# Decoder layer on 8 cores: the first loads of x cut in four, the first weight panel on ScalarE's queue, the square sum one step later

## The chip, the cores and the metric

The kernel runs on 8 cores of one Trainium2 chip, once per core with the same program and different data. Its time is the device time of the slowest core, in microseconds (us). A core has TensorE (PE, matrix products), VectorE (DVE), ScalarE (ACT), GpSimd (POOL) and the sync engine (SP), which here only issues transfers. 16 DMA engines per core move the data.

## The reference

One layer of a decoder on 512 tokens of width 1024. Cut to what matters here:

```python
hn = _rmsnorm(h, g_pre_mix[l])           # h * rsqrt(mean(h*h) + eps) * gain
proj = hn @ w_in[l]                      # all projections of three head groups
...
o_nsa = _nsa(...)                        # sparse attention: compressed, selected, windowed keys
o_dil = _dilated(...)                    # dilated window attention
o_hg  = _hgrn2(hq, hf, hi, hg, ...)      # gated linear recurrence
mix = jnp.concatenate([o_nsa, o_dil, o_hg], axis=-1) @ w_out[l]
h = h + _rmsnorm(mix, g_post_mix[l])
u = jnp.square(jax.nn.relu(_rmsnorm(h, g_pre_mlp[l]) @ w_up[l]))
h = h + _rmsnorm(u @ w_down[l], g_post_mlp[l])
gate = jax.nn.sigmoid(_rmsnorm(h, g_ple[l]) @ w_ple_gate[l])
h = h + (p[l] @ w_ple_proj[l]) * gate
```

All of it is float32.

## The kernel before

Each core owns 64 of the 512 tokens for its outputs, but needs keys, values and recurrent state of all tokens up to its own, so it computes those projections for 512 tokens by itself. No core waits for another.

**Weights** come as 59 panels (`wst`), each 128 partitions by 2048 float32 (1 MB, 8 KB a row), in the order in which TensorE uses them. SP issues their loads in a fixed order into a ring of 9 slots, and later into 6 more; `load(n)` first waits until the panel that held the slot has been used. Panel 0 is `P_HF` (forget gates), panel 1 `P_KCV` (keys and values that get compressed), 2 to 4 are `P_HQ`, `P_HG`, `P_GT`, panel 5 is `P_HI`, panel 11 `P_K`.

**Split products.** The projections over 512 tokens are taken in three passes: x times its gain and the weights are each split into a high part (`Xhi`, first half of `W0`/`W1`, rounded by ScalarE) and a low part (`Xlo`, second half, subtracted by VectorE), and `three` multiplies high by high, low by high, high by low. So each arriving piece of x or of a split panel passes ScalarE, then VectorE, then TensorE.

**The start.** x comes transposed as 8 tiles `xt[k]` of 128 channels by 512 tokens (256 KB, 2 KB a row). SP issues the 8 tiles and, mixed with them, panel 0 in four quarters (256 KB each, 2 KB a row), then panel 1 whole. ScalarE's loop over k rounds tile k (L382), on even k also a quarter of panel 0 (L386), and for k < 4 squares the tile (L378, `square`). VectorE subtracts (L596, L601). TensorE first runs 42 filler passes (L876), then per k two products of three matmuls (L832, L833, L834 in `three`), 48 in all. ScalarE then squares tiles 4 to 7 and rounds panel 1 in quarters (L395); VectorE subtracts these quarters (L606). GpSimd adds the squares of the tiles up, one after the other, into `XSUM` (L329). `square(k)` for k >= 4 waits for the add that frees its buffer.

**The square sum.** For x's norm one matmul with ones (L892) sums `XSUM` over the channels. Its wait is for all seven adds (`sq_added`). It stands in the middle of the first half of panel 1's job (24 matmuls into bank 6), before tile k = 4; the second half is `rows_job` (24 matmuls into bank 7). From this sum a chain runs: ScalarE takes logarithm and exponential (L399, L400) to get `R` = 1/rms, VectorE scales panel 0's products by it (L591), works on the gates (L615 to L625), and only then subtracts for `P_HI` (`lo`, L585), which ScalarE has rounded (L368).

**After it** TensorE does the own tokens' jobs of panels 2 to 4 (L864), then `tile_pair(P_HI, 0)` (L832 to L834 with 256 columns), which waits for `ready(P_HI)` and for the scaled panel 0. L870 turns the own results and needs what ScalarE copies out at L413 and L415.

The order on each engine is the order in which the code is written; nothing is scheduled later.

Of the kernel before, what the change touches and what calls it, by code (L numbers as in the profile page):

```python
# [17 lines left out]
P = 128  # L18
NCORES = 8
SEQ, DM, DFF, PLE = 512, 1024, 4096, 256  # L20
# [3 lines left out]
KT = DM // P  # L24
# [39 lines left out]

FIRST_IN = (P_OUT,) + tuple(P_OUT + SLOTS + n for n in range(1, 6))
NBUF = 2
MIX_ORDER = (6, 7, 0, 1, 2, 3, 4, 5)

TILES = (0, 1, 4, 5, 2, 3, 6, 7)
# [47 lines left out]
def build(nc, xt, xo, pt, wst, gpre, gvec, gpost, pos, w2, ctab, lmask, cst, out):  # L117
# [3 lines left out]
    with ctx:  # L121
# [3 lines left out]
        def sem(name):  # L125
            return ctx.enter_context(nc.semaphore(name))
# [108 lines left out]
        XO, gpost_s = view(aR, 512), [view(aX2, 512), gpost_late]  # L235

        raw_in = [sem(f"raw_in{n}") for n in range(SLOTS + EXTRA)]
        w0_in = [sem(f"w0_in{n}") for n in range(4)]
        xt_in = [sem(f"xt_in{k}") for k in range(KT)]
        names = ("act_seq ad_done b_ready c2_ev c2_mm ch_done ch_mm ch_sig cmp_ev cmp_in const_in cs_arg cs_exp cs_mm cs_p "  # L240
                 "ct_done dec_done dpv_done dve_seq dvt_mm g_sig gain_in gate_mm gate_sig h_done h_rms h_sq half_done "
                 "hgo_ev hgo_mm hgo_sq hgt_ev hi_done hi_first hi_part ht_mm hx hy kd_done kdec_in kk_done kt_ev kt_mm "
# [33 lines left out]
        @block.sync  # L276
        def _(sp):
            def load(n):
                s = slot_of[n]
                if before[n] is not None:  # L280

                    if before[n] in SPLIT:
                        sp.wait_ge(S["lo_done"], SPLIT.index(before[n]) + 1)
                    else:
                        sp.wait_ge(S["w_used"], before[n] + 1)
                elif s >= SLOTS:

                    sp.wait_ge(*((S["hgo_mm"], 1), (S["w_used"], P_D0 + 1), (S["w_used"], P_D0 + 1), (S["s_mm"], 7), (S["s_ev"], 7), (S["pv_done"], 5))[s - SLOTS])
                sp.dma_start(ring[s][:, 0:width(n)], wst[n, :, 0:width(n)]).then_inc(raw_in[s], 16)

            for k in range(KT):
                sp.dma_start(XT[:, k, :], xt[k]).then_inc(xt_in[k], 16)  # L292
                if k % 2 == 0:
                    c = slice(k * 256, (k + 2) * 256)
                    sp.dma_start(ring[0][:, c], wst[0, :, c]).then_inc(w0_in[k // 2], 16)
            load(P_KCV)
            sp.dma_start(consts, cst).then_inc(S["const_in"], 16)
            for n in range(P_KCV + 1, FIRST_IN[-1]):
                if n == P_K:

                    sp.wait_ge(S["cmp_in"], 8 * 16)
                load(n)
                if n == FIRST_IN[0]:

                    for a in range(2):
                        sp.dma_start(gpost_s[a], gpost[:, a, :]).then_inc(S["late_in"], 16)

            sp.dma_start(XO, xo).then_inc(S["late_in"], 16)
            load(FIRST_IN[-1])
            for n in range(FIRST_IN[-1] + 1, N_PANELS):  # L310
                load(n)
            for q in range(2):
                c = slice(q * 256, (q + 1) * 256)
                sp.wait_ge(S["o_done"], q + 1)
                sp.dma_start(out[:, c], G[:, c]).then_inc(S["out_sent"], 16)
            sp.wait_ge(S["out_sent"], 32)
# [36 lines left out]
        def _(act):  # L353
# [14 lines left out]
                nc.scalar.activation(w_hi(n, 0, PAN), ring[s], ACT.Copy).then_inc(S["hi_done"], 1)  # L368

            act.dma_start(gpre_s, gpre).then_inc(S["gain_in"], 16)  # L370
            act.wait_ge(S["ones_set"], 1)
            nc.scalar.activation(st[:, 59:60], eps[:, 0:1], ACT.Sqrt)
            act.wait_ge(S["gain_in"], 16)
# [4 lines left out]
                nc.scalar.activation(SQX[:, k % 4, :], XT[:, k, :], ACT.Square).then_inc(S["x_sq"], 1)  # L378

            for k in range(KT):  # L380
                act.wait_ge(xt_in[k], 16)
                nc.scalar.activation(Xhi[:, k, :], XT[:, k, :], ACT.Copy, scale=gpre_s[:, k:k + 1]).then_inc(S["x_hi"], 1)  # L382
                if k % 2 == 0:
                    c = slice(k * 256, (k + 2) * 256)
                    act.wait_ge(w0_in[k // 2], 16)
                    nc.scalar.activation(W0[:, 0, c], ring[0][:, c], ACT.Copy).then_inc(S["hi_done" if k == 6 else "hi_first"], 1)  # L386
                if k < 4:
                    square(k)
            for k in range(4, KT):
                square(k)  # L390

            act.wait_ge(raw_in[slot_of[P_KCV]], fill_of[P_KCV])
            for q in range(4):
                c = slice(q * 512, (q + 1) * 512)
                nc.scalar.activation(w_hi(P_KCV, c.start, c.stop), ring[slot_of[P_KCV]][:, c],  # L395
                                     ACT.Copy).then_inc(S["hi_done" if q == 3 else "hi_part"], 1)
# [425 lines left out]
        def _(pe):  # L822
# [63 lines left out]
            for k in range(KT):  # L886
                if k % 2 == 0:
                    pe.wait_ge(*((S["lo_part"], k // 2 + 1) if k < 6 else (S["lo_done"], 2)))
                if k == 4:

                    pe.wait_ge(S["sq_added"], KT - 1)
                    mm(bank[4][:, :], ones, XSUM, start=True, stop=True).then_inc(S["r_mm"], 1)  # L892
                ins = three(bank[6][:, :], W(P_KCV, k * 256, k * 256 + P), X(k, 0, SEQ), k == 0, k == KT - 1)
            ins.then_inc(S["half_done"], 1)
            rows_job(P_KCV, P, bank[7][:, :]).then_inc(S["w_used"], 1)

            pe.wait_ge(S["x_own"], 1)
# [443 lines left out]
```

## Time and profile before

| | |
|---|---|
| median of 2 runs | 241.17 us (240.85 to 241.5) |
| the profiled execution, its own time | 241.21 us |
| its span on the slowest core (core 1) | 239.4 us |
| spans of the eight cores | 236.5 to 239.4 us |
| PE, ACT, DVE, POOL busy on that core | 92%, 34%, 34%, 8% |
| DMA | 66.87 MB, mean 279 GB/s |

The span runs from the first to the last instruction of a core. The 1.8 us between span and time lie around the program and are not touched by anything below. Engine times in the sections below are core 1's, counted from the start of its span, where no other core is named.

### The profile page before, as it was taken

The page shows a single profiled execution, that of the slowest core. Times are in us where ns is not written, and L with a number is a line of the kernel's source. Part 1 is how long each engine was busy: PE and PEld are TensorE (multiplying, and loading weights), DVE is VectorE, ACT ScalarE, POOL GpSimd, SP SyncE. Part 2 cuts the span into 40 slices and gives each one's busy share as a digit, 9 for nine tenths or more (in the row PEclk, how much of TensorE's full clock was granted, in tenths as well). Part 3 has the DMA queues.
Part 4 walks back from the last instruction along what each step waited for, and adds up shares of the span by engine and source line. Part 5 has one row for each costly group of instructions (what it writes and reads, how often), then busy time and mean ns, then how long its engine had stood idle before and what let it go on. Part 6 is the DMA issues. An engine that isn't in the chain of part 4 may idle for free.

```text
span 239.4 us, 3581 instructions; the slowest of 8 cores (236.5 to 239.4 us)
## 1 busy us (share of the span) xinstructions
PE 220.4 (92%) x1521; PEld 141.7 (59%) x1521; DVE 82.1 (34%) x161; ACT 82.3 (34%) x136; POOL 18.7 (8%) x31
## 2 busy tenths in 40 slices
PE   8988999999989999999999999899999999647692
PEld 8865778986778797977779795234333333111220
DVE  1585589981954323225653310210100100000402
ACT  3778469474245326105612335210110200000221
POOL 1338705100000000000000000000000000000000
PEclk9999999999999999999999999999999999999799
DMA  6999999819999999980439398999999999999941
GB/s 145 239 338 327 313 313 355 245 47 281 307 335 342 338 347 353 342 316 1 178 109 312 131 328 261 289 331 333 333 339 335 346 339 352 342 352 344 341 149 44
DMA packets 11712, 66.87 MB, mean 279 GB/s; under 512 B 1584, under 2 KB 2128, under 8 KB 4272
## 3 DMA queue, kind: packets, MB, share of 16 engines
q1 hardware_dynamic: 10944, 64.21, 80.9%
q0 software_dynamic: 608, 2.43, 3.3%
q8 instruction: 12, 0.20, 0.3%
q14 instruction: 4, 0.03, 0.1%
q10 hardware_dynamic: 144, 0.00, 0.0%
HBM read 65.85 MB, written 0.26 MB: 276 GB/s over the span
## 4 chain that ended last, share of the span: by engine, by line
PE 68%; DMA 21%; DVE 5%; SPq 3%; ACT 1%; issue 1%
DMA late<-wst 16%; PE bank L1195 12%; PE bank L832 11%; PE bank L834 10%; PE bank L833 10%; PE bank L1121 8%; DMA arena<-wst 5%; PE bank L864 4%; PE bank L994 2%; SPq L292 2%; DVE arena L686 2%; PE bank L1020 2%; PE bank L947 2%; PE bank L1007 1%; PE bank L870 1%; DVE W L585 1%
## 5 line engine op out<-in xcount | busy, mean ns | idle before, releaser
L1121 PE MATMUL bank<-arena 128*64 128x512 f32 x176 | 42.2, 614 | 6.8 <-DMA arena<-wst 6.7
L832 PE MATMUL bank<-Xhi,W 128*128 128x512 f32 (+1 forms) x80 | 30.9, 386 | 1.8 <-DVE W L606 1.0
L1121 PEld LDWEIGHTS bank<-arena 128*64 128x64 f32 x176 | 11.9, 140 | 31.2 <-issue 18.8
L834 PE MATMUL bank<-Xhi,W 128*128 128x512 f32 (+1 forms) x80 | 29.4, 368 | 0.0
L833 PE MATMUL bank<-Xlo,W 128*128 128x512 f32 (+1 forms) x80 | 29.4, 367 | 0.0
L832 PE MATMUL bank<-W,Xhi 128*128 128x256 f32 x96 | 27.8, 290 | 0.0
L833 PE MATMUL bank<-W,Xhi 128*128 128x256 f32 x96 | 27.1, 283 | 0.0
L834 PE MATMUL bank<-W,Xlo 128*128 128x256 f32 x96 | 27.1, 283 | 0.0
L1195 PE MATMUL bank<-arena 128*64 128x512 f32 x112 | 25.0, 595 | 0.6 <-DVE arena L799 0.6
L832 PEld LDWEIGHTS bank<-Xhi,W 128*128 128x128 f32 x80 | 15.1, 188 | 7.4 <-DVE W L606 1.9
L832 PEld LDWEIGHTS bank<-W,Xhi 128*128 128x128 f32 x96 | 18.4, 191 | 1.3 <-issue 1.2
L788 DVE TENSOR_TENSOR arena<-bank,arena 128x512 f32<-128x512 f32 x2 | 1.4, 692 | 51.1 <-ACT arena L536 51.1
L833 PEld LDWEIGHTS bank<-W,Xhi 128*128 128x128 f32 x96 | 18.4, 192 | 0.0
L834 PEld LDWEIGHTS bank<-W,Xlo 128*128 128x128 f32 x96 | 18.4, 191 | 0.0
L834 PEld LDWEIGHTS bank<-Xhi,W 128*128 128x128 f32 x80 | 15.1, 189 | 2.6
L1195 PEld LDWEIGHTS bank<-arena 128*64 128x64 f32 x112 | 8.4, 137 | 13.8 <-issue 13.7
L833 PEld LDWEIGHTS bank<-Xlo,W 128*128 128x128 f32 x80 | 15.1, 189 | 2.4 <-issue 0.2
L585 DVE TENSOR_TENSOR W<-arena,W 128x2048 fp32r<-128x2048 f32 x6 | 13.7, 2291 | 6.9 <-ACT W L368 6.9
L536 ACT ACTIVATE arena<-bank 128x512 f32<-128x512 f32 x2 | 1.2, 597 | 34.4 <-PE bank L1121 34.4
L368 ACT ACTIVATE W<-arena 128x2048 fp32r<-128x2048 f32 x6 | 11.4, 1907 | 4.5 <-PE bank L834 3.6
L329 POOL TENSOR_TENSOR arena<-arena 128x512 f32<-128x512 f32 x7 | 10.1, 1444 | 13.6 <-ACT arena L378 13.2
L596 DVE SCALAR_TENSOR_TENSOR Xlo<-arena,Xhi 128x512 fp32r<-128x512 f32 x8 | 7.2, 905 | 6.9 <-ACT Xhi L382 6.9
(213 smaller groups left out, 266.6 us busy)
## 6 DMA issues: line engine op xcount, KB each, us to landing
arena<-wst SPq DMA_DIRECT2D x52, 1024.0 KB, 19.0
late<-wst SPq DMA_DIRECT2D x5, 1024.0 KB, 18.9
arena<-xt SPq DMA_DIRECT2D x8, 256.0 KB, 8.4
arena<-ctab POOLq DMA_DIRECT2D x1, 1424.0 KB, 13.1
arena<-wst SPq DMA_DIRECT2D x4, 256.0 KB, 8.0
arena<-arena POOLq DMA_DIRECT2D x8, 64.0 KB, 6.7
arena<-gpost SPq DMA_DIRECT2D x2, 256.0 KB, 16.1
arena<-xo SPq DMA_DIRECT2D x1, 256.0 KB, 8.8
```

The source lines that it names most:

```text
L292: sp.dma_start(XT[:, k, :], xt[k]).then_inc(xt_in[k], 16)
L329: nc.gpsimd.tensor_tensor(XSUM, SQX[:, 0, :] if k == 1 else XSUM, SQX[:, k % 4, :], ALU.add).then_inc(S["sq_added"], 1)
L368: nc.scalar.activation(w_hi(n, 0, PAN), ring[s], ACT.Copy).then_inc(S["hi_done"], 1)
L585: V2.tensor_tensor(w_lo(n, 0, PAN), ring[slot_of[n]], w_hi(n, 0, PAN).bitcast(fp32), ALU.subtract).then_inc(S["lo_done"], 1)
L596: V2.scalar_tensor_tensor(out=Xlo[:, k, :], in0=XT[:, k, :], scalar=gpre_s[:, k:k + 1], in1=Xhi[:, k, :].bitcast(fp32), op0=ALU.mult, op1= ...
L686: ins = V2.tensor_tensor(CT[b][:, 8 * mh:8 * mh + 8, k, :], src, bias, ALU.add)
L832: mm(dst, a[0], b[0], start=start, stop=False)
L833: mm(dst, a[0], b[1], start=False, stop=False)
L834: return mm(dst, a[1], b[0], start=False, stop=stop)
L864: ins = mm(dst[r, 0:w], X2[:, k, :], ring[slot_of[n]][:, k * w:(k + 1) * w], start=(k < 2), stop=(k >= KT - 2))
L1121: ins = mm(dst[half * OWN:(half + 1) * OWN, :], x, ring[slot_of[n]][:, o:o + 512], start=start, stop=stop)
L1195: ins = mm(bank[up_banks[h][b]][half * OWN:(half + 1) * OWN, :], XL[:, k, :], ring[slot_of[n]][:, c:c + 512], start=(i == 0), stop=(i == K ...
```

## The change

- x is handed over with all eight tiles side by side in a row of 16 KB per partition (`xt` is 128 by 4096), and SP loads it in four pieces: tile 0, tile 1, tiles 2 and 3, tiles 4 to 7. Their rows are 2, 2, 4 and 8 KB long.
- Panel 0 is no longer loaded by SP. ScalarE issues it in three pieces behind its load of the gain: the parts for k = 0, 1, for k = 2, 3 and for k = 4 to 7. Rows of 2, 2 and 4 KB.
- ScalarE waits only at the first tile of each piece, for x as for panel 0.
- `square(7)` moves behind the first two quarters of panel 1's rounding.
- The matmul with ones that takes the square sum moves from before k = 4 of panel 1's first half to behind that half.

```diff
+FIRST_X, FIRST_W = ((0, 1), (1, 2), (2, 4), (4, 8)), ((0, 2), (2, 4), (4, 8))
...
-            for k in range(KT):
-                sp.dma_start(XT[:, k, :], xt[k]).then_inc(xt_in[k], 16)
-                if k % 2 == 0:
-                    c = slice(k * 256, (k + 2) * 256)
-                    sp.dma_start(ring[0][:, c], wst[0, :, c]).then_inc(w0_in[k // 2], 16)
+            for a, b in FIRST_X:
+                sp.dma_start(XT[:, a:b, :].rearrange("p k t -> p (k t)"), xt[:, a * SEQ:b * SEQ]).then_inc(xt_in[a], 16)
             load(P_KCV)
...
             act.dma_start(gpre_s, gpre).then_inc(S["gain_in"], 16)
+            for a, b in FIRST_W:
+                act.dma_start(ring[0][:, a * 256:b * 256], wst[0, :, a * 256:b * 256]).then_inc(w0_in[a], 16)
...
             for k in range(KT):
-                act.wait_ge(xt_in[k], 16)
+                if k in xt_in:
+                    act.wait_ge(xt_in[k], 16)
                 nc.scalar.activation(Xhi[:, k, :], XT[:, k, :], ACT.Copy, scale=gpre_s[:, k:k + 1]).then_inc(S["x_hi"], 1)
                 if k % 2 == 0:
                     c = slice(k * 256, (k + 2) * 256)
-                    act.wait_ge(w0_in[k // 2], 16)
+                    if k in w0_in:
+                        act.wait_ge(w0_in[k], 16)
...
-            for k in range(4, KT):
+            for k in range(4, 7):
                 square(k)
 
             act.wait_ge(raw_in[slot_of[P_KCV]], fill_of[P_KCV])
             for q in range(4):
+                if q == 2:
+                    square(7)
...
-                if k == 4:
-
-                    pe.wait_ge(S["sq_added"], KT - 1)
-                    mm(bank[4][:, :], ones, XSUM, start=True, stop=True).then_inc(S["r_mm"], 1)
                 ins = three(bank[6][:, :], W(P_KCV, k * 256, k * 256 + P), X(k, 0, SEQ), k == 0, k == KT - 1)
             ins.then_inc(S["half_done"], 1)
+            pe.wait_ge(S["sq_added"], KT - 1)
+            mm(bank[4][:, :], ones, XSUM, start=True, stop=True).then_inc(S["r_mm"], 1)
             rows_job(P_KCV, P, bank[7][:, :]).then_inc(S["w_used"], 1)
```

Where instructions move, the rows below are the engine's own order (the line numbers of the changed file are up to 4 off).

ScalarE at the end of the loop over the tiles and at panel 1, before:

```order
L382 ACTIVATE Xhi<-arena 128x512 [waits xt_in4]
L386 ACTIVATE W<-arena 128x512 [waits w0_in2]
L382 ACTIVATE Xhi<-arena 128x512 [waits xt_in5]
L382 ACTIVATE Xhi<-arena 128x512 [waits xt_in6]
L386 ACTIVATE W<-arena 128x512 [waits w0_in3]
L382 ACTIVATE Xhi<-arena 128x512 [waits xt_in7]
L378 ACTIVATE arena<-arena 128x512 [waits sq_added] x4
L395 ACTIVATE W<-arena 128x512 [waits raw_in1]
L395 ACTIVATE W<-arena 128x512 x3
```

and now:

```order
L383 ACTIVATE Xhi<-arena 128x512 [waits xt_in4]
L388 ACTIVATE W<-arena 128x512 [waits w0_in4]
L383 ACTIVATE Xhi<-arena 128x512 x2
L388 ACTIVATE W<-arena 128x512
L383 ACTIVATE Xhi<-arena 128x512
L378 ACTIVATE arena<-arena 128x512 [waits sq_added] x3
L399 ACTIVATE W<-arena 128x512 [waits raw_in1]
L399 ACTIVATE W<-arena 128x512
L378 ACTIVATE arena<-arena 128x512 [waits sq_added]
L399 ACTIVATE W<-arena 128x512 x2
```

Six waits on pieces of x and panel 0 have become two, both for a whole half, and one of the four squares has moved between the quarters.

TensorE around the border between the two halves of panel 1 (bank 6 is the first half, bank 7 the second, bank 4 the square sum), before:

```order
L834 MATMUL bank6<-Xhi,W1 128x512
L892 MATMUL bank4<-arena 128x512
L832 MATMUL bank6<-Xhi,W1 128x512
L833 MATMUL bank6<-Xlo,W1 128x512
L834 MATMUL bank6<-Xhi,W1 128x512
```

and now:

```order
L838 MATMUL bank6<-Xhi,W1 128x512
L896 MATMUL bank4<-arena 128x512
L836 MATMUL bank7<-Xhi,W1 128x512
L837 MATMUL bank7<-Xlo,W1 128x512
L838 MATMUL bank7<-Xhi,W1 128x512
```

The sum stood ahead of the last 12 matmuls of the first half and now stands behind them, with the 24 of the second half after it.

## Rows read from the trace of the kernel before

**Rows 1.** The cores: span and mean granted clock.

```profile
core 1: 239.4 us, clock 0.991
```

**Rows 2.** The chain that ended last, core 1: start us, us, what.

```profile
8.30 12.38 DMA arena<-wst
...
44.81 0.28 PE bank L870 x3
...
195.86 37.21 DMA late<-wst
```

**Rows 3.** Windows: us; busy (instructions) of PE, PEld, DVE, ACT, POOL; PEclk; DMA share; GB/s.

```profile
10.00:14.00 4.00, 3.94 (x17) 2.67 (x16) 2.78 (x4) 3.51 (x7) 2.79 (x3) 1.00 0.93 289
14.00:18.00 4.00, 3.26 (x14) 2.38 (x14) 3.37 (x6) 2.70 (x5) 0.12 (x1) 1.00 1.02 325
150.00:190.00 40.00, 38.66 (x212) 14.00 (x210) 4.29 (x11) 4.41 (x11) 0.00 (x0) 1.00 0.99 330
```

**Rows 4.** Timeline of ScalarE: start us, us, instruction, and its idle time before.

```profile
3.64 0.72 ACT L382 ACTIVATE Xhi<-arena 128x512 fp32r<-128x512 f32 x1 [0.97 <-DMA arena<-gpre]
...
9.80 0.63 ACT L386 ACTIVATE W<-arena 128x512 fp32r<-128x512 f32 x1 [0.48 <-DMA arena<-wst]
...
17.17 0.72 ACT L382 ACTIVATE Xhi<-arena 128x512 fp32r<-128x512 f32 x1 [0.39 <-DMA arena<-xt]
...
17.80 2.18 ACT L378 ACTIVATE arena<-arena 128x512 f32<-128x512 f32 x4
...
20.70 2.20 ACT L395 ACTIVATE W<-arena 128x512 fp32r<-128x512 f32 x4 [0.72 <-DMA arena<-wst]
...
26.67 0.69 ACT L399 ACTIVATE arena<-bank,arena 128x512 f32<-128x512 f32 x1 [2.48 <-PE bank L892]
...
41.79 0.18 ACT L415 ACTIVATE arena<-bank 128x18 f32<-128x18 f32 x1
```

**Rows 5.** Timeline of VectorE.

```profile
14.60 0.68 DVE L601 TENSOR_TENSOR W<-arena,W 128x512 fp32r<-128x512 f32 x1
...
17.92 0.75 DVE L596 SCALAR_TENSOR_TENSOR Xlo<-arena,Xhi 128x512 fp32r<-128x512 f32 x1 [0.42 <-ACT Xhi L382]
21.36 4.69 DVE L606 TENSOR_TENSOR W<-arena,W 128x512 fp32r<-128x512 f32 x4 [2.69 <-ACT W L395]
...
34.81 2.29 DVE L585 TENSOR_TENSOR W<-arena,W 128x2048 fp32r<-128x2048 f32 x1
```

**Rows 6.** Timeline of GpSimd.

```profile
18.49 6.41 POOL L329 TENSOR_TENSOR arena<-arena 128x512 f32<-128x512 f32 x4 [4.37 <-ACT arena L378]
```

**Rows 7.** Timeline of TensorE.

```profile
8.38 0.48 PE L832 MATMUL bank<-Xhi,W 128*128 128x512 f32 x1
...
20.75 0.39 PE L834 MATMUL bank<-Xhi,W 128*128 128x512 f32 x1
...
22.11 0.50 PE L832 MATMUL bank<-Xhi,W 128*128 128x512 f32 x1 [0.96 <-DVE W L606]
...
25.51 1.13 PE L892 MATMUL bank<-arena 128*128 128x512 f32 x2
...
29.23 0.39 PE L832 MATMUL bank<-Xhi,W 128*128 128x512 f32 x1
...
34.45 0.39 PE L834 MATMUL bank<-Xhi,W 128*128 128x512 f32 x1
...
38.80 0.39 PE L832 MATMUL bank<-W,Xhi 128*128 128x256 f32 x1
```

**Rows 8.** Core 0: first matmul of P_HI on TensorE, and SP's load at 134 us.

```profile
38.09 0.39 PE L832 MATMUL bank<-W,Xhi 128*128 128x256 f32 x1
...
134.33 2.38 SPq L289 DMA_DIRECT2D arena<-wst  x2
```

**Rows 9.** Core 1: SP's same load.

```profile
135.05 2.38 SPq L289 DMA_DIRECT2D arena<-wst  x2
```

**Rows 10.** Windows of core 1 around a stretch at a lower clock.

```profile
224.00:225.00 1.00, 0.20 (x4) 0.20 (x4) 0.93 (x4) 0.00 (x0) 0.00 (x0) 1.00 1.01 352
...
226.00:227.00 1.00, 1.00 (x4) 0.37 (x4) 0.20 (x2) 0.00 (x0) 0.00 (x0) 0.50 1.01 287
```

More of the change, by code:

```diff
@@ L237, in build @@
         raw_in = [sem(f"raw_in{n}") for n in range(SLOTS + EXTRA)]
-        w0_in = [sem(f"w0_in{n}") for n in range(4)]
-        xt_in = [sem(f"xt_in{k}") for k in range(KT)]
+        w0_in = {a: sem(f"w0_in{a}") for a, _ in FIRST_W}
+        xt_in = {a: sem(f"xt_in{a}") for a, _ in FIRST_X}
         names = ("act_seq ad_done b_ready c2_ev c2_mm ch_done ch_mm ch_sig cmp_ev cmp_in const_in cs_arg cs_exp cs_mm cs_p "
@@ L1326 @@
         maps.append({
-            "xt": _np.ascontiguousarray(local.T.reshape(KT, P, SEQ)),
+            "xt": _np.ascontiguousarray(local.T.reshape(KT, P, SEQ).transpose(1, 0, 2).reshape(P, KT * SEQ)),
             "xo": _np.ascontiguousarray(folded(x[own])),
```

## The prediction, made before the change was run

> **What bounds the kernel now.** I read the spans of the cores first, then the chain of waits, then the timelines of the first 45 us engine by engine. Core 1 is the slowest with 239.4 us [rows 1]; all numbers are its own unless I name another. The chain [rows 2] ends in a long piece of weight transfers, 37.2 us that end just before the last products, so the last hundred microseconds run at the pace of the transfers. But this stream is started by the front: SP issues the load at 135.05 us only when TensorE has released a slot, and on core 0 the same load stands at 134.33 [rows 8, 9]. The first matmul of P_HI stands at 38.80 on core 1 and at 38.09 on core 0 [rows 7, 8]. A difference of 0.71 at 38 us is still 0.72 at 134 us. So between 38 and 135 us nothing waits for a clock of its own, and what the change does to the 38.80 is what it does to the stream's start, and, as the stream's length does not depend on it, to the end. I therefore have to find one time: when the first matmul of P_HI starts.
>
> Before it, TensorE begins with real work at 8.38, when the filler ends, and has the 48 matmuls of panel 0 behind it at about 21.1; panel 1 starts at 22.11, after a wait; the square sum stands at 25.51 [rows 7]. The pitch of a matmul is 0.227 us (24 from 29.23 to 34.45), so 48 of them are 10.9 and the unhindered end of panel 0 would be 19.3. That leaves 2.8 us of waits until 22.11 that better loads could win. Panel 1's start hangs on its load, for ScalarE waits 0.72 until 20.70, with all squares done [rows 4].
>
> **The change part by part.** Call T the time at which tiles 4 to 7 of x have landed. In the changed order it decides nearly everything, because ScalarE now waits there once for the whole second half.
>
> *The loads up to T.* Three of the 4 MB that come first are x and panel 0. Before, the fifth of the twelve quarter-MB loads landed at 9.80 and the twelfth at 17.17 [rows 4], 1.05 us each or 4.2 us per MB with rows of 2 KB; panel 1, 1 MB with rows of 8 KB, came 3.5 us later, at 20.70. Now the first MB (two tiles, two quarters) has the same rows and the same place: 8.75. The second, with 4 KB rows, lies between 3.5 and 4.2, say 3.85; the third takes 3.5. T = 16.1. By mean rates it is 289 GB/s at 10 to 14 us against 330 in the steady stream of 8 KB rows [rows 3]; the last 2.1 MB at 330 take 6.4, T = 15.1. No row shows 4 KB pieces from two queues side by side. The bounds are 17.2 (long rows save nothing) and 12.4 (330 GB/s from the first tile's arrival at 3.64 on, 2.9 MB). I take **15.6**, the middle of the two estimates, since both are nearer to what the rows show than the bounds.
>
> Both queues carry equal pieces, so tiles 2 and 3 and the last part of panel 0 arrive together, one third before T, at about 12.1. Two results of this: TensorE, which could take k = 2 at 8.38 + 12 x 0.227 = 11.1, gets it about 2.4 later than the arrival, at 14.5, and finishes k = 3 at 17.2, before it needs k = 4. That wait is hidden behind T. ScalarE's three added DMA issues at the start are hidden too: the filler holds TensorE until 8.38, and the first tile is rounded from 3.64 and needs 2.1 us until both its parts and panel 0's are ready (0.63, 0.63, 0.68 and hand-over). That leaves 2.6, or 0.85 for each issue; a longer one would cost what it is longer.
>
> *Behind T.* ScalarE: tile 4 is rounded (0.63 until the next can start, from 17.17 to 17.80), then the quarter of panel 0 (0.63); VectorE subtracts the tile (0.75) and the quarter (0.68) [rows 4, 5]. Tile 4 is ready at T + 0.7 + 0.8 + 0.7 and hand-over, T + 2.3. TensorE then needs 24 matmuls, 5.45: panel 0 ends at T + 7.75 = 23.35, against 21.1 before. **This is the loss:** before, the tiles 4 to 6 passed ScalarE while the last was still coming.
>
> ScalarE is done with four tiles, two quarters and three squares (9 pieces, 0.55 to 0.63 each) at T + 5.2 = 20.8, the landing of panel 1 (T + 3.5) is then covered, and its first quarter is low and high at T + 6.5 to T + 7.5. TensorE does not wait for it. GpSimd adds the last four squares from T + 4.2; they take 6.41 [rows 6] and VectorE's four subtractions beside them 4.69 instead of 4 x 0.68 [rows 5], so the last quarter is ready by T + 11.8 even if it starts a microsecond late, and TensorE wants it at T + 7.75 + 18 x 0.227 = T + 11.85. No wait, but no slack either; 0.3 if it slips. The adds end at T + 10.6, so moving square(7) costs nothing.
>
> *The sum.* The first half ends at T + 13.2 = 28.8, and the sum stands there, against 25.51: 3.3 later. From it the chain for R and the low part of P_HI takes 25.51 to 37.10, 11.6 [rows 5, 7]. TensorE's own way to P_HI was 13.3 (25.51 to 38.80) and loses the 12 matmuls that now precede the sum: 10.6. The 1.7 of slack becomes a **wait of 1.0**. P_HI starts at 28.8 + 11.6 + 0.1 = 40.5, against 38.80: **+1.7**. Written in T: T + 24.9. The later turn of the own results (44.81, its last copy at 41.79 to 41.97 [rows 2, 4]) keeps 2.84 - 1.7 = 1.1 of slack relative to TensorE, so nothing further is lost.
>
> The profiled execution took 241.21, the median 241.17, no difference to speak of. With 1.7 more, **242.9**. The break-even is T = 38.8 - 24.9 = 13.9.
>
> *A rule that speaks to the rows.* 2 KB rows ran at 289 GB/s and 8 KB rows at 330 [rows 3]. The Trainium skill, "DMA: Bandwidth & Descriptors", section Specifications, has 512 B as the least transfer for line rate, by which 2 KB rows are as good as 8 KB and only the loss is left. The same page, section Issuing engines are not separate DMA queues, says that a second issuing engine only saves issue time. The trace disagrees mildly with the first; the second no row here shows, and it would leave my sum as it is.
>
> **The rivals.**
>
> *1. The loads come much faster.* If T falls under 13.9 the kernel is faster than before. For it: only 289 GB/s moved at 10 to 14 us with the engines 93% busy, and two queues may fill gaps. Against: they are already 93% to 102% busy [rows 3]. At T = 12.4 P_HI starts at 37.3, 1.5 earlier: 239.7. The floor is TensorE itself: panel 0 ending at 19.3 gives T = 11.55, 2.3 earlier, 238.9. I give this 0.25, centre 240.0.
>
> *2. The rows save nothing.* T stays 17.2, P_HI at 42.1, 3.3 later: 244.5. This is what the rule above gives. For it: the late landings of the slowest engine may come from something that counts bytes. Against: 4.2 against 3.5 us per MB. 0.12.
>
> *3. TensorE's clock falls.* Its wait before k = 2 is 3.4 us long. Behind a stretch with matmuls for a fifth of it the granted clock went from 1.00 to 0.50 [rows 10], 2.4 to 1.2 GHz. Then the 12 matmuls of k = 2 and 3 take up to 2.7 longer, 19.9 instead of 17.2, and pass T + 2.3 = 17.9 by 2.0; panel 1's subtractions have no slack before, so 1 to 2 arrive: 244.3. 0.10.
>
> *4. The order does not bite.* The slowest core's T comes early enough that gain and loss cancel, 240.7 to 241.7. 0.10.
>
> *5. Slower by over 2%.* ScalarE's queue starved beside SP's longer rows would hold tile k = 4's quarter until panel 1 is in, at T + 3.5 instead of T + 0.7: 2.8 more, 245.6, and with 17.2 for T 247. 0.03.
>
> My own case has 0.40 and runs from 241.8 to 243.9 (T from 14.5 to 16.6). Cases of both signs hold most of the chance.
>
> **How the numbers follow.** Predicted is 242.9. The range for 8 in 10 has to take in most of rival 1 and of 2 and 3: 239.5 to 244.7. Two per cent, 4.8 us, is about what a measurement of this kernel can tell from no change. Faster by that would need more than the floor of TensorE allows (2.3), 0.02; slower by that is rival 5 and a bit, 0.04; within, 0.94.
>
> **What would show it.** In the changed profile: SP's third and fourth x load landing at about 12.1 and 15.6, seen in ScalarE's wait ahead of the fifth rounding of x, the longest of the start; TensorE idle ahead of k = 2 from 11.1 to 14.5, and panel 0's end at 23.3; no wait of ScalarE for panel 1; VectorE's L606 group again near 4.7 in total; the sum at 28.8; and a wait of 1.0 of TensorE for VectorE's low part of P_HI, which was none. From there to SP's load at 135 the distance should be the 96.25 of before (38.80 to 135.05). I am wrong if x's fourth load lands before 13.9, or if the distance of the sum to P_HI is not 11.7, or if the stream's length changes with its start.

## The result and the profile after

The changed kernel takes 244.81 us (median of 11 runs, 244.02 to 247.93) where the kernel before, run beside it, takes 241.61 (10 runs, 240.71 to 242.9). The ratio is 1.0125 with an interval of 1.0095 to 1.0155: **slower by 3.0 us**, where 1.7 were predicted. In many runs below one die ran at a lower clock than the other; these are left out of every ratio, and six of the twelve have none for that reason.

The cores come first: span and mean granted clock, as in [rows 1].

```profile
core 0: 241.6 us, clock 0.986
core 1: 237.4 us, clock 0.982
core 2: 242.4 us, clock 0.986
core 3: 238.7 us, clock 0.986
core 4: 242.6 us, clock 0.984
core 5: 236.6 us, clock 0.988
core 6: 237.6 us, clock 0.988
core 7: 243.8 us, clock 0.979
```

In this execution the spans fall into two groups. Of each pair of neighbours one core is long (0, 2, 4, 7) and one short (1, 3, 5, 6). Core 1, the slowest before at 239.4, is 2.0 us faster now. The rest is read on core 7, the slowest, with core 1 as its counterpart.

ScalarE of core 7, the timeline as in [rows 4]: start us, us, instruction, and the idle time before it.

```profile
1.17 1.42 ACTq L370 DMA_DIRECT2D arena<-wst  x3
...
8.10 0.63 ACT L388 ACTIVATE W<-arena 128x512 fp32r<-128x512 f32 x1 [3.30 <-DMA arena<-wst]
...
12.38 0.63 ACT L388 ACTIVATE W<-arena 128x512 fp32r<-128x512 f32 x1 [1.21 <-DMA arena<-wst]
...
17.10 0.72 ACT L383 ACTIVATE Xhi<-arena 128x512 fp32r<-128x512 f32 x1 [2.44 <-DMA arena<-xt]
...
20.00 0.70 ACT L383 ACTIVATE Xhi<-arena 128x512 fp32r<-128x512 f32 x1
...
22.17 1.14 ACT L399 ACTIVATE W<-arena 128x512 fp32r<-128x512 f32 x2
```

The first 2 KB-row part of panel 0 is rounded at 8.10, after a wait of 3.30. T, the landing of tiles 4 to 7, is 17.10, and the last tile is rounded 2.90 later, at 20.00; before, the last tile was rounded when it landed, at 17.17 [rows 4]. Panel 1 (L399) no longer waits for its load.

The same of core 1:

```profile
14.19 0.73 ACT L383 ACTIVATE Xhi<-arena 128x512 fp32r<-128x512 f32 x1 [1.14 <-DMA arena<-xt]
...
17.09 0.71 ACT L383 ACTIVATE Xhi<-arena 128x512 fp32r<-128x512 f32 x1
```

There T is 14.19, 2.9 us earlier. T by core, 0 to 7: 17.32, 14.19, 17.44, 13.76, 17.58, 13.91, 14.81, 17.10; the mean is 15.76.

What the DMA engines moved from 10 to 14 us, the columns of [rows 3], on core 0, then on core 1:

```profile
10.00:14.00 4.00, 3.39 (x14) 2.56 (x15) 2.57 (x4) 3.44 (x7) 2.02 (x2) 1.00 0.91 296
```

```profile
10.00:14.00 4.00, 3.19 (x14) 2.06 (x13) 2.72 (x3) 2.54 (x5) 2.25 (x3) 1.00 0.99 370
```

296 GB/s on the one neighbour, 370 on the other.

TensorE of core 7, against [rows 7]:

```profile
9.60 0.47 PE L836 MATMUL bank<-Xhi,W 128*128 128x512 f32 x1 [1.49 <-DVE W L605]
...
13.88 0.47 PE L836 MATMUL bank<-Xhi,W 128*128 128x512 f32 x1 [1.28 <-DVE W L605]
...
19.36 0.76 PE L836 MATMUL bank<-Xhi,W 128*128 128x512 f32 x1 [2.20 <-DVE W L605]
...
22.48 0.44 PE L837 MATMUL bank<-Xlo,W 128*128 128x512 f32 x1
...
31.85 1.02 PE L896 MATMUL bank<-arena 128*128 128x512 f32 x2
...
43.38 0.39 PE L836 MATMUL bank<-W,Xhi 128*128 128x256 f32 x1 [0.99 <-DVE W L589]
```

Work starts at 9.60 behind a wait (8.38 before); k = 2 starts at 13.88 and k = 4 at 19.36, each behind a wait. Seven rows from 19.36 on are 0.63 us or longer, the eighth, at 22.48, is 0.44. The sum stands at 31.85 and P_HI at 43.38, behind a wait of 0.99 for VectorE's low part. Before, they stood at 25.51 and 38.80.

The clock in those microseconds, windows of core 7 (PEclk is the third number from the right):

```profile
18.00:19.00 1.00, 0.00 (x0) 0.00 (x0) 1.00 (x2) 1.00 (x3) 0.00 (x0) 1.00 0.94 328
19.00:20.00 1.00, 0.64 (x2) 0.58 (x3) 1.00 (x3) 1.00 (x3) 0.00 (x0) 0.58 0.99 322
20.00:21.00 1.00, 1.00 (x4) 0.81 (x3) 1.00 (x2) 1.00 (x3) 0.00 (x0) 0.50 0.94 340
22.00:23.00 1.00, 1.00 (x5) 0.76 (x4) 0.18 (x1) 1.00 (x3) 0.95 (x1) 0.72 0.96 370
...
72.00:76.00 4.00, 3.28 (x30) 2.73 (x30) 1.59 (x1) 1.66 (x4) 0.57 (x1) 0.72 0.81 296
76.00:80.00 4.00, 4.00 (x17) 3.21 (x16) 2.78 (x3) 2.25 (x2) 0.00 (x0) 0.85 0.85 300
```

The granted clock goes from 1.00 to 0.50, 2.4 to 1.2 GHz, in the microsecond in which TensorE takes up k = 4 behind its wait. The seven matmuls from 19.36 to 22.48 have a pitch of 0.446 on average instead of 0.227, which is 1.5 us, of which 1.4 arrive at P_HI. Before, the clock was 1.00 from 14 to 26 us on every core. A second fall, at 72 to 80 us, stands on cores 4 and 7 alone.

At the end, the last outputs and the load of [rows 9], on SP of core 7:

```profile
141.16 2.38 SPq L290 DMA_DIRECT2D arena<-wst  x2
...
240.93 1.14 SPq L313 DMA_DIRECT2D out<-arena  x2
```

and the outputs on SP of core 1 before:

```profile
236.51 1.13 SPq L315 DMA_DIRECT2D out<-arena  x2
```

**Where the time came from**, slowest core against slowest core (core 7 now, core 1 before): the outputs start 240.93 - 236.51 = 4.42 later. P_HI starts 43.38 - 38.80 = 4.58 later. From P_HI to SP's load it is 97.78 instead of the 96.25 of [rows 7, 9], 1.53 more, the second clock fall. From the load to the outputs it is 99.77 instead of 101.46, 1.69 less. The sum is 4.42. This execution took 245.8, 1.0 more than the median, so its sizes are somewhat larger than the 3.0 that the ratio gives; the mechanisms at the front are those on which the experiments bear.

### The profile page after: what moved, and what is told of

Read it like the earlier page. It is cut to its first block, busy times and chain, and to the rows that moved or that the text cites. A ratio compares the mean times of both kernels' runs of the same rounds, so it can differ in the third digit from the quotient of the medians.

```text
span 243.8 us, 3575 instructions; the slowest of 8 cores (236.6 to 243.8 us)
## 1 busy us (share of the span) xinstructions
PE 222.2 (91%) x1521; PEld 144.3 (59%) x1521; DVE 82.7 (34%) x161; ACT 81.8 (34%) x136; POOL 19.1 (8%) x31
## 4 chain that ended last, share of the span: by engine, by line
PE 67%; DMA 19%; DVE 9%; ACT 3%; issue 1%; SPq 1%; DVEq 0%
DMA arena<-wst 13%; PE bank L1197 11%; PE bank L836 11%; PE bank L837 10%; PE bank L838 10%; PE bank L1123 9%; DMA arena<-xt 6%; PE bank L996 2%; PE bank L868 2%; DVE W L589 2%; DVE arena L690 2%; PE bank L1022 2%; PE bank L949 1%; PE bank L1009 1%; PE bank L874 1%; PE bank L1092 1%
## 5 line engine op out<-in xcount | busy, mean ns | idle before, releaser
L836 PE MATMUL bank<-Xhi,W 128*128 128x512 f32 (+1 forms) x80 | 32.0, 400 | 5.0 <-DVE W L605 5.0
L837 PE MATMUL bank<-Xlo,W 128*128 128x512 f32 (+1 forms) x80 | 30.4, 379 | 0.0
L838 PE MATMUL bank<-Xhi,W 128*128 128x512 f32 (+1 forms) x80 | 30.2, 377 | 0.0
L836 PEld LDWEIGHTS bank<-Xhi,W 128*128 128x128 f32 x80 | 15.7, 197 | 10.2 <-issue 4.4
L838 PEld LDWEIGHTS bank<-Xhi,W 128*128 128x128 f32 x80 | 15.7, 196 | 2.9
L837 PEld LDWEIGHTS bank<-Xlo,W 128*128 128x128 f32 x80 | 15.8, 198 | 2.7 <-issue 0.2
## 6 DMA issues: line engine op xcount, KB each, us to landing
arena<-wst SPq DMA_DIRECT2D x52, 1024.0 KB, 15.9
```

Of the source, the lines that this page charges most:

```text
L836: mm(dst, a[0], b[0], start=start, stop=False)
L837: mm(dst, a[0], b[1], start=False, stop=False)
L838: return mm(dst, a[1], b[0], start=False, stop=stop)
```

## The experiments

Two theories stood at first. A: the grouped second half of x costs the time (ScalarE waits once for tiles 4 to 7, so the last tile is rounded 3 us behind the landing), and the moved sum adds little. B: the moved sum, or the second queue, costs it. Later a third question came, whether the row length matters. T is read everywhere as the start of tile 4's rounding behind its wait, "last tile" as the start of tile 7's. Before, P_HI starts 21.7 us behind the last tile in the mean of the cores and 13.29 behind the sum.

**1. The loads alone.** The changed kernel with the sum and `square(7)` put back.

```diff
+                if k == 4:
+                    pe.wait_ge(S["sq_added"], KT - 1)
+                    mm(bank[4][:, :], ones, XSUM, start=True, stop=True).then_inc(S["r_mm"], 1)
...
-            for k in range(4, 7):
+            for k in range(4, KT):
```

> The changed kernel with the sum and square(7) put back: the loads alone. Loads theory (the single wait for tiles 4 to 7, which land at 14 us on one core of a pair and at 17 to 17.6 on the other, and the clock that falls in the wait): the late cores keep their shape, panel 0 ends near 26; only the 1.0 us at P_HI goes, ratio 1.007 to 1.010. Rival (the sum's move is most of the loss): ratio 1.000 to 1.003.

Measured: ratio 1.0094 (1.0056 to 1.0131), most of the loss. TensorE of core 7:

```profile
27.80 1.13 PE L894 MATMUL bank<-arena 128*128 128x512 f32 x2
...
41.07 0.39 PE L834 MATMUL bank<-W,Xhi 128*128 128x256 f32 x1
```

No wait ahead of P_HI. P_HI stands 21.5 to 21.7 behind the last tile on all eight cores. In the changed kernel it stands 21.8 to 22.1 behind it on the early cores. So on these loads the moved sum costs about 0.3 us. The reason is in the same rows: with T = 16.52 on core 7, the sum that was not moved stands at T + 11.3, where TensorE's 36 matmuls behind k = 4 alone would put it at T + 10.4; the late low parts of panel 1 hold it up.

These are the loads of the changed kernel, but neither its T nor its clock came out the same. T is 14.19 to 18.14 with a mean of 16.20, and only one pair of neighbours lies more than 0.5 apart. The clock fell on three cores, at 10.8 to 14.4 us, behind the first wait or the one ahead of k = 2, and on none behind k = 4, though core 1 waited as long there as the late cores of the changed kernel (2.20 to 3.10):

```profile
19.34 0.47 PE L834 MATMUL bank<-Xhi,W 128*128 128x512 f32 x1 [2.88 <-DVE W L603]
```

**2. The sum alone**, on the old loads. Three times.

```diff
-                if k == 4:
-                    pe.wait_ge(S["sq_added"], KT - 1)
-                    mm(bank[4][:, :], ones, XSUM, start=True, stop=True).then_inc(S["r_mm"], 1)
                 ins = three(bank[6][:, :], W(P_KCV, k * 256, k * 256 + P), X(k, 0, SEQ), k == 0, k == KT - 1)
             ins.then_inc(S["half_done"], 1)
+            pe.wait_ge(S["sq_added"], KT - 1)
+            mm(bank[4][:, :], ones, XSUM, start=True, stop=True).then_inc(S["r_mm"], 1)
...
-            for k in range(4, KT):
+            for k in range(4, 7):
...
             for q in range(4):
+                if q == 2:
+                    square(7)
```

> The kernel before with the third part alone: the square sum behind panel 1's first half, square(7) behind two quarters of panel 1. Chain theory (the sum is the start of the chain to the low part of P_HI, 11.6 us, and only 1.7 us of slack stood there): TensorE waits 1.0 us for VectorE ahead of P_HI on every core, the rest is as before, +1.0 us, ratio 1.004. Rival (the sum stands out of the way and panel 1's first half runs through): 0 to -0.5 us, ratio 0.998 to 1.000, and no wait at P_HI.

> The sum-only kernel once more, for undisturbed times. Chain theory: the trace has shown the distance from the sum to P_HI at 11.5 us on all cores (13.3 before) and P_HI about 1.1 us later in the mean, so +1.0 to 1.2 us, ratio 1.004 to 1.005. Rival (something later gives it back): ratio 0.998 to 1.001.

> The sum-only kernel for a third time, since two measurements left the time open. Chain theory: 1.0 to 1.2 us slower, ratio 1.004 to 1.005, a wait of 0.99 ahead of P_HI. Rival (given back later): 0.998 to 1.001 with the same wait.

Measured: the first and third have no ratio; the one time that counts of each is 243.02 and 242.64. The second has 1.001 (0.9951 to 1.0069), which is inconclusive: anything from 1.2 us faster to 1.7 slower. The trace is clear, core 4 of the third:

```profile
28.62 1.02 PE L894 MATMUL bank<-arena 128*128 128x512 f32 x2
...
35.06 4.10 PE L866 MATMUL bank<-arena 128*64 128x256 f32 x48
...
40.15 0.38 PE L834 MATMUL bank<-W,Xhi 128*128 128x256 f32 x1 [0.99 <-DVE W L587]
```

From the sum to P_HI it is 11.53 us instead of 13.29, and the last 0.99 of it is a wait. P_HI stands 22.5 to 22.9 behind the last tile in this trace (up to 24.3 in the other two), about 1.0 more than before, and in the mean of the cores at 39.6, 40.2 and 39.5 in the three traces against 38.46. The move costs 1.0 us or somewhat more of P_HI's start on the old loads; in the time this is not resolved.

**3. The queue alone.** The kernel before with panel 0's four quarters issued by ScalarE.

```diff
-                if k % 2 == 0:
-                    c = slice(k * 256, (k + 2) * 256)
-                    sp.dma_start(ring[0][:, c], wst[0, :, c]).then_inc(w0_in[k // 2], 16)
...
+            for q in range(4):
+                act.dma_start(ring[0][:, q * 512:(q + 1) * 512], wst[0, :, q * 512:(q + 1) * 512]).then_inc(w0_in[q], 16)
```

> The kernel before with panel 0's four quarters issued by ScalarE behind the gain, x in its eight loads of 2 KB rows on SP, eight waits as before. Queue theory (the second queue brings panel 0's first quarter late, 8 to 9 us on one core of a pair against 5.3 to 6.8 before, and sets the two cores of a pair apart): TensorE starts at 9.4 or later on four cores, ratio 1.004 or more. Row theory (long pieces are at fault, the queue is not): start at 8.4 on all cores and a ratio of 0.998 to 1.001.

Measured: 1.0001 (0.9977 to 1.0025), so the time is the same. ScalarE of core 2:

```profile
1.17 3.06 ACTq L369 DMA_DIRECT2D arena<-wst  x4
...
7.80 0.63 ACT L385 ACTIVATE W<-arena 128x512 fp32r<-128x512 f32 x1 [1.43 <-DMA arena<-wst]
...
16.73 0.71 ACT L381 ACTIVATE Xhi<-arena 128x512 fp32r<-128x512 f32 x1
```

The expected late start came (TensorE at 8.5 to 9.4, the first quarter at 7.0 to 7.9 where it was 5.26 to 6.85), the expected loss did not: the last tile is rounded at 15.9 to 17.0, at or a little before its old place (mean 16.5 against 16.8). P_HI stands 0.4 later in the mean of the cores, 38.9 against 38.46, which the time does not show. The second queue costs nothing by itself that the time shows, and theory B has lost one half.

**4. Long rows, one queue.** Kernel 1 with the pieces of panel 0 issued by SP again, each behind a piece of x. What is left of the change are the grouped order, the single waits and the long rows.

```diff
-            for a, b in FIRST_X:
+            for i, (a, b) in enumerate(FIRST_X):
                 sp.dma_start(XT[:, a:b, :].rearrange("p k t -> p (k t)"), xt[:, a * SEQ:b * SEQ]).then_inc(xt_in[a], 16)
+                if i < 3:
+                    u, v = FIRST_W[i]
+                    sp.dma_start(ring[0][:, u * 256:v * 256], wst[0, :, u * 256:v * 256]).then_inc(w0_in[u], 16)
...
-            for a, b in FIRST_W:
-                act.dma_start(ring[0][:, a * 256:b * 256], wst[0, :, a * 256:b * 256]).then_inc(w0_in[a], 16)
```

> x in four loads and panel 0 in three with the same long rows, but all from SP, in the order x 0, panel 0 k=0,1, x 1, panel 0 k=2,3, x 2-3, panel 0 k=4-7, x 4-7; the sum and square(7) as before. If the second queue sets the cores of a pair apart: the first quarter lands at 5.3 to 6.8 again, tiles 4 to 7 near 15 on all cores, ratio 0.998 to 1.004. If long rows or the single wait do it: tiles 4 to 7 at 17 on half of the cores and the clock at 0.5 behind the wait, ratio 1.007 to 1.010 as with the loads alone.

Measured: 1.0134 (1.0095 to 1.0173), the full loss without the second queue and without the moved sum. T is 13.98 to 17.82, mean 16.25; the latest P_HI stands at 43.9, and five cores show a fallen clock.

**5. Short rows, grouped.** The kernel before, all rows 2 KB as they were, one queue, with only the order and the waits of kernel 4, and ScalarE waits for each group as a whole. Twice.

```diff
-            for k in range(KT):
-                sp.dma_start(XT[:, k, :], xt[k]).then_inc(xt_in[k], 16)
-                if k % 2 == 0:
-                    c = slice(k * 256, (k + 2) * 256)
-                    sp.dma_start(ring[0][:, c], wst[0, :, c]).then_inc(w0_in[k // 2], 16)
+            for xs, qs in (((0,), (0,)), ((1,), (1,)), ((2, 3), (2, 3)), ((4, 5, 6, 7), ())):
+                for k in xs:
+                    sp.dma_start(XT[:, k, :], xt[k]).then_inc(xt_in[k], 16)
+                for q in qs:
+                    c = slice(q * 512, (q + 1) * 512)
+                    sp.dma_start(ring[0][:, c], wst[0, :, c]).then_inc(w0_in[q], 16)
...
-                act.wait_ge(xt_in[k], 16)
+                for j in {0: (0,), 1: (1,), 2: (2, 3), 4: (4, 5, 6, 7)}.get(k, ()):
+                    act.wait_ge(xt_in[j], 16)
...
-                    act.wait_ge(w0_in[k // 2], 16)
+                    for q in {0: (0,), 2: (1,), 4: (2, 3)}.get(k, ()):
+                        act.wait_ge(w0_in[q], 16)
```

> One queue, eight loads of x and four of panel 0, all with rows of 2 KB and the old layout of x, but in the order and with the waits of the one-queue kernel with long rows: ScalarE waits for tiles 2 and 3 together and for tiles 4 to 7 together. If the single wait is the loss and the rows are not: tiles 4 to 7 complete at 16 to 17.5 on all cores, P_HI at 40.6 to 42.5, ratio 1.008 to 1.014, like the long rows' 1.013. If the long rows are (they set the two cores of a pair 3 us apart): the cores lie within 1.5 us of each other, ratio 1.003 to 1.006.

> The kernel with short rows and the single waits once more for its time. Its first trace had tile 4 rounded at 15.3 to 16.9 us on seven cores and 18.1 on one, and P_HI at 39.9 to 41.5 on five, 43.1 and 44.6 on two. Wait theory: ratio 1.008 to 1.014. Row theory: 1.003 to 1.006.

Measured: the first has no ratio (one time that counts, 244.14), the second 1.0147 (1.0089 to 1.0205). The whole loss is there with the old rows. Its T is 15.19 to 17.77 with a mean of 16.2, that of the long rows 16.25: **the rows of 4 and 8 KB bring nothing at T that a trace can tell.** (The changed kernel and kernel 1, with the same loads, have means of 15.76 and 16.20, so a difference of 0.4 between single traces tells nothing.) Core 6, ScalarE, and then its windows:

```profile
17.77 0.72 ACT L384 ACTIVATE Xhi<-arena 128x512 fp32r<-128x512 f32 x1 [4.72 <-DMA arena<-xt]
```

```profile
18.00:22.00 4.00, 1.97 (x5) 1.62 (x6) 3.47 (x6) 4.00 (x8) 0.03 (x1) 0.51 0.98 326
22.00:26.00 4.00, 4.00 (x13) 3.14 (x12) 2.46 (x3) 3.98 (x8) 3.71 (x3) 0.64 0.96 307
```

ScalarE waits 4.72 us for the group, TensorE is busy for 1.97 of the next 4 us, and its clock is at 0.51 (1.2 GHz). Neither the long rows nor the second queue nor the moved sum is needed for the loss; the grouping is enough. Whether it is the order or the wait was not parted by a run: a grouped order with a wait for each tile was not run. The landings in this trace speak for the wait. The four tiles land one behind the other, on core 0 at 13.87, 14.52, 15.22 and 15.93, and the last one no later than before (16.1 in the mean of the cores against 16.8). ScalarE of core 7 in the changed kernel needs 2.90 from the start of tile 4 to that of tile 7, 1.75 from tile 5 and 1.14 from tile 6. An estimate from these: with a wait for each tile, tile 7 would be rounded at 16.6 in the mean of the cores. With the one wait it is rounded at 19.1, and in the kernel before at 16.8. By this estimate the wait makes the 2.5 us of tile 7's delay, and the order next to nothing.

**6. A finer last group.** Kernel 4 with tiles 4 to 7 in two pieces of 4 KB rows and two waits.

```diff
-FIRST_X = ((0, 1), (1, 2), (2, 4), (4, 8))
+FIRST_X = ((0, 1), (1, 2), (2, 4), (4, 6), (6, 8))
```

> The one-queue kernel with long rows, but tiles 4 to 7 of x in two loads with rows of 4 KB and a wait for each. Wait theory: tiles 4 and 5 pass ScalarE some 1.5 us before the last land, P_HI 1.5 us earlier than with one load, ratio 1.003 to 1.007. Row theory (the spread between cores is the loss, however fine the wait): late cores stay at 17 to 18 for the last tiles, ratio 1.009 to 1.013.

Measured: one time that counts, 244.6, so no ratio. P_HI stands at 39.5 to 41.5 and once at 43.0, mean 40.5, against 41.56 in kernel 4 and 38.46 before. Half a group gives back a third of the delay in the trace; the time doesn't confirm it. Core 0, ScalarE:

```profile
16.47 0.72 ACT L384 ACTIVATE Xhi<-arena 128x512 fp32r<-128x512 f32 x1 [4.01 <-DMA arena<-xt]
```

Even the first half of the group comes only at 16.47 here. Tiles 4 and 5 are issued behind all of panel 0 in this order, where tile 4 came ahead of half of it before; on this core that speaks for the order, or the size of the pieces, as a cause beside the wait.

**7. Filler against the clock fall.** The changed kernel with five small matmuls into an unused bank ahead of k = 2 and of k = 4. They compute nothing that is used. Twice.

```diff
+                if k in (2, 4):
+                    for _ in range(5):
+                        mm(bank[5][:, 0:P], ones, ones, start=True, stop=True)
                 pe.wait_ge(S["x_lo"], k + 1)
```

> The changed kernel with five filler matmuls on TensorE (ones by ones, into the bank of the warm-up) ahead of its waits for tiles 2 and 4. Clock theory: on the late cores the granted clock stays at 1.00 behind the wait, the 7 matmuls at 0.43 us run at 0.23, the late cores' P_HI is up to 1.4 us earlier, ratio 1.007 to 1.010 against 1.0125. Rival (the clock's fall costs nothing because panel 1's low parts are the bound): clock stays at 1.00 and the ratio is 1.012 to 1.014.

> The filler kernel once more for its time. In its first trace the distance from the rounding of the last tile to P_HI was 21.7 to 22.2 us on all cores, where the changed kernel's late cores have 23.3. Clock theory: ratio 1.006 to 1.009, against 1.0125 for the changed kernel. Rival (the tail gives the difference back): 1.011 to 1.013.

Measured: no time that counts in either, so no ratio. Core 0 of the second trace (span 241.3, clock 0.988): ScalarE, the window behind it, and P_HI.

```profile
17.71 0.72 ACT L383 ACTIVATE Xhi<-arena 128x512 fp32r<-128x512 f32 x1 [3.14 <-DMA arena<-xt]
...
20.68 0.71 ACT L383 ACTIVATE Xhi<-arena 128x512 fp32r<-128x512 f32 x1
```

```profile
18.00:22.00 4.00, 4.00 (x23) 3.38 (x22) 3.53 (x6) 4.00 (x8) 0.02 (x1) 1.00 0.94 307
```

```profile
42.47 0.39 PE L836 MATMUL bank<-W,Xhi 128*128 128x256 f32 x1 [0.98 <-DVE W L589]
```

T is as late as on the late cores of the changed kernel, but the clock stays at 1.00 (from 14 to 26 us on all eight), and P_HI stands 21.8 behind the last tile, where those had 23.3 to 23.4. Kernel 1, whose clock fell on no core behind k = 4, has 21.5 to 21.7 there. So the 1.4 to 1.5 us between the two groups of cores is the clock fall. Behind k = 2 and k = 4 it came on none of the 16 cores of the two filler traces and on five of the 16 of the changed kernel and kernel 1; on one core of the first filler trace it came at 12.2 us, behind a wait of 2.80 ahead of the first matmul, where no filler stands. That speaks for TensorE's idling as the cause, but the length of a wait does not decide it alone, as the 2.88 of kernel 1 shows. What the fall is worth in the time stays open.

**8. Only the later quarters on the second queue.** The kernel before, quarter 0 from SP behind tile 0, quarters 1 to 3 from ScalarE.

```diff
-                if k % 2 == 0:
-                    c = slice(k * 256, (k + 2) * 256)
-                    sp.dma_start(ring[0][:, c], wst[0, :, c]).then_inc(w0_in[k // 2], 16)
+                if k == 0:
+                    sp.dma_start(ring[0][:, 0:512], wst[0, :, 0:512]).then_inc(w0_in[0], 16)
...
+            for q in range(1, 4):
+                act.dma_start(ring[0][:, q * 512:(q + 1) * 512], wst[0, :, q * 512:(q + 1) * 512]).then_inc(w0_in[q], 16)
```

> The kernel before with the first quarter of panel 0 left on SP behind tile 0 and the other three issued by ScalarE. With all four on ScalarE the last tile of x was rounded at 15.9 to 17.0 us (15.8 to 17.6 before), but TensorE started at 8.5 to 9.4 and not at 8.3. If the late start is what took that gain back: start at 8.3, P_HI 0.3 to 0.6 us earlier than before, ratio 0.997 to 0.999. Rival (panel 1's landing is the bound, and it does not move): ratio 0.999 to 1.001.

Measured: 1.0057 (1.0023 to 1.009), slower, where no change or a small gain was expected. ScalarE of core 0, then TensorE:

```profile
9.74 0.72 ACT L383 ACTIVATE Xhi<-arena 128x512 fp32r<-128x512 f32 x1 [1.00 <-DMA arena<-xt]
...
12.13 0.72 ACT L383 ACTIVATE Xhi<-arena 128x512 fp32r<-128x512 f32 x1 [1.15 <-DMA arena<-xt]
```

```profile
14.39 0.47 PE L833 MATMUL bank<-Xhi,W 128*128 128x512 f32 x1 [1.44 <-DVE W L602]
```

Three quarters issued at once on the second queue get their share of the engines from the start, ahead of tiles 1 and 2, which SP's queue needs first: tile 1 is rounded at 8.4 to 9.98 instead of 7.0 to 7.9. Two queues give up the order of arrival that one queue holds. Three of the eight cores (1, 4, 6) also show a fallen clock between 12 and 18 us, so not all of the 0.57% need come from the arrival itself. No experiment gave a version that beats both kernels; the queue alone equals the kernel before.

## Why the prediction was right or wrong

The direction and the grouping as the cause held. T on the slowest core, the clock ahead of k = 4 and the worth of the long rows did not: 242.9 was forecast and 244.81 came, a rise of 3.0 against 1.7. As it stands 244.81 lies 0.1 above the range; with the measured ratio on the 241.17 from which the prediction started it is 244.2, inside it. P_HI missed by more than the time did. In the profiled execution, on core 7, it is 2.9 later than the forecast 40.5, a second clock fall added 1.5, and the shorter stream gave 1.7 back. That the end came out nearer than its terms is luck.

- **The grouping is the loss: shown.** Kernel 5 has nothing else of the change, and has 1.0147. That within it the wait counts and not the order rests on the estimate given there.
- **P_HI = T + 24.9: right where the clock stays.** Early cores have T + 24.8 to T + 25.3. The steps in it held too: TensorE takes k = 4 at T + 2.26 on core 7 (2.3 foretold); from the sum to P_HI it is 11.53 on all cores (11.7); the wait ahead of P_HI is 0.98 to 0.99 (1.0); ScalarE's wait for panel 1 is gone. VectorE's subtractions of panel 1 and GpSimd's adds, which [rows 5, 6] have at 4.69 and 6.41, now stand so on core 7:

```profile
22.82 5.80 DVE L610 TENSOR_TENSOR W<-arena,W 128x512 fp32r<-128x512 f32 x4 [1.02 <-ACT W L399]
```

```profile
21.30 6.76 POOL L327 TENSOR_TENSOR arena<-arena 128x512 f32<-128x512 f32 x4 [4.71 <-ACT arena L378]
```

  VectorE's group is 1.1 longer than foretold, but it is over at 28.62 = T + 11.5, in time for the T + 11.8 in the sum. `square(7)` between the quarters is not needed for that: in kernel 1, where it is put back, the group takes 5.5 to 5.6. In both kernels a subtraction takes up to 1.8 instead of 0.68 while GpSimd adds, and in the changed one three of the four fall into that time where it was two before.
- **T = 15.6: the failed step, by a choice of core.** The mean of the eight T is 15.76. But the time is that of the slowest core, and the spread of T, 13.76 to 17.58, is wider than before: the last tile was then rounded at 15.83 to 17.62. The prediction centred T on mean rates; it had to be centred on the latest core. That even the mean fits is luck: the saving by long rows was not there, and the 17.2 from which it was taken was the last tile of core 1, while in the mean of the cores that tile landed at 16.8. With T = 17.10 the same working gives 42.0 for core 7, 1.5 more than forecast. For the early cores T passed near the break-even of 13.9, and P_HI stands there at 38.64 to 39.59, which is 0.2 to 1.2 later than on the same cores before.
- **The clock: right as a mechanism, at the wrong place.** It was a rival, for the wait ahead of k = 2. That wait is 1.28 on core 7, not 3.4, since the pieces did not arrive as evenly as assumed and TensorE started later, and the clock did not fall there. It fell behind the second wait, ahead of k = 4, where the prediction had counted on the wait being hidden by T. It costs 1.4 on the four late cores of this execution: 42.0 + 1.4 = 43.4, the 43.38 of the row. The Trainium skill, "TensorE: Matmul & The Clock Gate", Part 1, What's actually happening, has the clock follow how busy TensorE has been recently. The windows from 18 to 23 us and the filler kernel agree.
- **TensorE starts at 8.38: wrong on the late cores.** 9.60 to 10.72 there, 8.23 to 8.50 on the others. The filler covered ScalarE's issues (1.42 us for three) but not the first part of panel 0, which came at 8.10 to 9.22 from the second queue. The queue kernel, with starts of 8.5 to 9.4, kept its time; what a start of 9.6 or later costs while T decides was not tested.
- **Long rows save 1.6 us of T (15.6 against 17.2): wrong.** With one queue the means of T are 16.25 with long rows and 16.2 with short ones. The prediction had read 3.5 against 4.2 us per MB as an effect of the row. The Trainium skill's "DMA: Bandwidth & Descriptors", section Specifications, which has line rate from 512 B on, agrees with these two means; rival 2, built on it, gave 244.5, the nearest of all the cases, but its premise of a late T on all cores is not what came.
- **96.25 from P_HI to SP's load: right on six cores** (96.24), 97.8 on cores 4 and 7 by the second clock fall.
- **"The stream's length does not depend on its start": wrong in this execution.** From SP's load to the first output it is 99.08 in the mean of the cores, 100.28 before; it gives back 1.2 us, on early and late cores alike. What shortens it wasn't looked for.

## What to carry to other kernels

A transfer that feeds a pipeline is worth its rows only if the consumer can start on its first part: grouping four tiles under one wait turned a rounding that kept pace with the arrival into 3 us of work behind it, and the row length gave nothing in return. A prediction of a landing time has to be made for the latest core, with the spread between cores as a term of its own. Where a longer wait is put ahead of TensorE, reckon with what the granted clock can take behind it, 1.4 us on four cores here and nothing on others, even if the wait itself is hidden.

## What was not expected of the hardware

- **Neighbours part.** In the trace of the changed kernel one core of each neighbouring pair moves 351 to 370 GB/s from 10 to 14 us and the other 286 to 303, and T differs by 2.3 to 3.7 us between them. Which one is ahead isn't fixed by its number (1, 3, 5, but 6 in the last pair). Uneven shares are not new: in the kernel before the pairs have 207 and 317, 217 and 314, 230 and 323, 265 and 289 GB/s in this window. Nor do the same loads always set T apart: in kernel 1 it differs by over 0.5 us in one pair of four. The two together move 637 to 666 GB/s, where it was 524 to 554 before. The Trainium skill, "HBM Reference", section Specifications (TRN2), has the two cores of a pair share their memory's bandwidth. The traces don't contradict that, but why the shares are so uneven stays open.
- **A second queue changes the order of arrival**: the first quarter comes at 7.0 to 7.9 in the queue kernel instead of 5.26 to 6.85, and the last tile lands 0.8 earlier in the mean of the cores (16.0 against 16.8). The Trainium skill, "DMA: Bandwidth & Descriptors", section Issuing engines are not separate DMA queues, says that all transfers interleave on the same 16 engines and that a second issuer saves issue time alone. The 1.0001 agrees; kernel 8, with 1.0057, shows that a second queue can also cost.
- **A late clock fall** at 72 to 80 us, 1.53 us dear, on two of the four late cores. It does not hang on the late front: with the sum alone, on the old loads, core 7 has it too in two traces (clock 0.90 from 72 to 80 us in the third, 97.8 from P_HI to SP's load). Its cause was not tested.
